# First attention layer of a two-layer MoE transformer: everything up to the rotated heads as one stage, and two modulation rows moved

### Which function is being tuned?

```python
shift1, scale1, gate1, shift2, scale2, gate2 = split(silu(c) @ ada_w[i] + ada_b[i], 6)   # 1024 -> 6 x 1024, for c and c_ctx
u  = rms_norm(h, norm_mix_pre[i]) * (1 + scale1) + shift1        # 512 tokens x 1024
p  = u @ w_in                                                    # 1024 -> 1184
q_mla      = rms_norm(p[:, 0:256], q_norm) @ w_q_up              # 256 -> 768  (8 heads of 64 + 32)
k_nope, v  = rms_norm(p[:, 256:384], kv_norm) @ w_kv_up          # 128 -> 1024 (8 heads of 64 + 64)
k_pe       = p[:, 384:416]                                       # shared by the 8 heads
gq, gk, gv = p[:, 416:1184]                                      # 8 + 2 + 2 heads of 64
gq, gk     = rms_norm per head, with gains                       # rotary embedding on q_pe, k_pe, gq, gk (latents only)
o = concat(attention(q_mla, k_mla, v), attention(gq, gk, gv)) @ w_out
h = h + gate1 * rms_norm(o);  v = rms_norm(h) * (1 + scale2) + shift2;  h = h + gate2 * rms_norm(moe(v))
```

### What was edited?

The stages 1 to 4 and the first block of stage 5 become one block, `front`. What differs from before:

- `scale` and `shift` are not read back from DRAM: TensorE multiplies a 2 x 128 selection (ones times a row of the identity) with the finished row (`spread`, L949), which puts the row into all 128 partitions, and ScalarE and VectorE copy it out. The rows are still stored.
- Biases 0 and 1 are issued ahead of `x`, and `ada_w` chunk 3 ahead of the first store. The `w_in` chunks follow in the same loop on SP, each once a product has freed its slot.
- The first projection chunk is taken tile by tile behind the transposes (`turn`, L959). The latents of tile t are normed on ScalarE and VectorE once its first chunk is out (`latents`), and turned behind the second chunk's products. The grouped heads are normed and rotated by VectorE from the third chunk on. `q_up` and `kv_up` run tile by tile.
- All projection outputs are copied out by ScalarE, `k_heads` directly from the accumulators. There are six accumulator banks for them.
- The zeros of the padded keys are written by GpSimd at the start.
- Rows 4 and 5 go to the attentions: the first makes 4 to 9, the second 10 to 15, six each. Their places are behind the items 5k+3.
- In `product` the groups of the row before are added before the new chunk is waited for.

```diff
-            first, rows = self.modulation(0, 4), self.modulation(4, 2)
-            self.first_rows(first)
...
-                gqa_rows = self.modulation(11, 5, banks=(3,))
+                    self.front(self.modulation(0, 4), proj, q, kv, kz, o, uT, kf)
+                    self.mla_heads(q, kv, kf, o, s2)
...
+                gqa_rows = self.modulation(10, 6, banks=(3,))
...
-            row_after = {5 * k + 4: k for k in range(rows.count)} if rows else {}
+            row_after = {5 * k + 3: k for k in range(rows.count)} if rows else {}
...
+                def _(sp):
...
+                    self.stream.load(sp, rows.at[0] + WSLOTS, 0)
+                    rows.load_first(sp)
+                    for t in range(NT):
...
+                    for i in range(rows.count):
+                        self.stream.load(sp, rows.at[i] + 1 + WSLOTS, 0)
+                        rows.store(sp, i)
+                        if i + rows.SLOTS < rows.count:
+                            rows.load_bias(sp, i + rows.SLOTS)
...
+                def _(pe):
...
+                    def spread(n):
+                        pe.wait_ge(rows.s_row, n + 1)
...
+                        for g in range(2):
+                            mm = pe.matmul(ps[:, 2 * (n % 2) + g, :], select[:, g, :], rows.rows[:, n % rows.SLOTS, :], start=True, stop=True)
...
+                    for t in range(NT):
+                        turn(t)
+                        if t:
+                            project("in0", 0, t - 1)
+                    project("in0", 0, NT - 1)
+                    for t in range(NT):
+                        project("in1", 0, t)
+                        turn_latents(t)
+                    for t in range(NT):
+                        project("in2", 0, t)
+                    for name, half, t in items[3 * NT:]:
+                        project(name, half, t)
...
+                def _(act):
...
+                    for i in range(3):
+                        rows.part_out(act, i)
+                        rows.row_out(act, i)
+                        if i:
+                            spread_out(i - 1)
+                    act.wait_ge(s_const, 16)
+                    act.wait_ge(s_in, 16 * NT)
+                    for t in range(NT):
+                        self.inverse_rms(chain, act, self.h[:, t, :], junk[:], ss[:, t, 2:3], r[:, t, 2:3], D).then_inc(s_r, 1)
+                    rows.part_out(act, 3)
+                    spread_out(2)
+                    rows.row_out(act, 3)
+                    spread_out(3)
```

More of the change, by code:

```diff
@@ L296, in product @@
         mm.then_inc(self.s_mm, 1)
-        if i and len(self.banks) > 1:
+    def product(self, pe, i):
+        if i:
             self.add_groups(pe, i - 1)
+        self.multiply(pe, i)
         if i == self.count - 1:
@@ L412, in build @@
             self.clear_semaphores()
[L417 to L465, removed]
     def rows_stored(self, sp, layer, ffn, parts):
@@ L1013, in latents @@
         H10 = GH + GKV
[L1014 to L1020 removed]
+        TB, WB, BANKS = 0, 2, 6
@@ new lines, in front @@
+        items = [(f"in{j}", 0, t) for j in range(3) for t in range(NT)]
+        items += [(w, half, t) for t in range(NT) for w in ("q_up", "kv_up") for half in range(2)]
+        item = {x: k for k, x in enumerate(items)}
+        s_pj = self.sem(None, "projected")
+        at = {}
+        for j in range(3):
+            at[f"in{j}"] = self.stream.enter(a["att_w_in"][0][:, 512 * j:min(512 * (j + 1), ATT_IN)], KC, min(512, ATT_IN - 512 * j), s_pj, item[f"in{j}", 0, NT - 1] + 1)
+        at["q_up"] = self.stream.enter(a["mla_w_q_up"][0], 2, MH * QK, s_pj, item["q_up", 1, NT - 1] + 1)
@@ new lines, in front @@
+        at["kv_up"] = self.stream.enter(a["mla_w_kv_up"][0], 1, MH * (NOPE + MV), s_pj, item["kv_up", 1, NT - 1] + 1)
+        with ExitStack() as st:
+            cT = self.sb(st, "cT", [P, 2, KC])
+            select = self.sb(st, "select", [2, 2, P])
+            work = self.sb(st, "scale_shift", [P, 4 * D])
+            shift, scale = (work[:, i * 2 * D:(i + 1) * 2 * D].rearrange("p (g d) -> p g d", g=2) for i in range(2))
+            lat = work[:, 0:NT * (QLORA + KVLORA)].rearrange("p (t d) -> p t d", t=NT)
+            latT = work[:, 3 * 512:6 * 512].rearrange("p (c q) -> p c q", c=3)
+            junk = self.sb(st, "squares", [P, D])
+            head_squares = [junk[:, D - H10 * GD:], work[:, 6 * 512:6 * 512 + H10 * GD]]
+            tmp = self.sb(st, "swapped", [P, H10 * GD])
@@ new lines, in _ @@
+                    dve.wait_ge(s_const, 16)
+                    for g in range(2):
+                        dve.tensor_scalar(select[:, g, :], self.k("ones")[0:2, :], self.k("ident")[0:2, g:g + 1], None, ALU.mult).then_inc(s_sel, 1)
+                    for n in range(4):
+                        spread_out(n)
+                    dve.wait_ge(s_bd, 4)
+                    dve.wait_ge(s_ba, 4)
+                    norm(0)
+                    for t in range(1, NT):
+                        norm(t)
+                        turned(t - 1)
@@ new lines, in _ @@
+                    head_sums(0)
+                    for t in range(NT):
+                        if t + 1 < NT:
+                            head_sums(t + 1)
+                        norm_heads(t)
+                    for t in range(NL):
+                        dve.wait_ge(s_out, item["q_up", 1, t] + 1)
+                        qpe = q[:, t, :].rearrange("p (h d) -> p h d", h=MH)[:, :, NOPE:]
+                        chain(self.rope(chain, dve, qpe, tmp, ROPE, t))
+                    dve.wait_ge(s_kz, 1)
```

375 lines of the change are left out of this document (206 added, 169 removed).

### What did one profiled run look like?

One profiled execution on the slowest core, in us unless ns is written; L12 is line 12 of the kernel. 1 busy time (PEld: TensorE's weight loads), 2 busy tenths in 40 slices (PEclk: granted clock), 3 DMA queues, 4 the chain that ended last, 5 costly groups with the idle time before them and its releaser, 6 DMA issues. The chain is left out here.

```text
span 2286.1 us, 24465 instructions
## 1 busy us (share of the span) xinstructions
PE 1791.4 (78%) x7176; PEld 863.4 (38%) x7176; DVE 752.4 (33%) x2448; ACT 437.0 (19%) x963; POOL 296.6 (13%) x416
## 2 busy tenths in 40 slices
PE   2674989978999999999947995575868777876871
PEld 0242655444444444444414443333433322322320
DVE  0215343354333333333326424343332212221214
ACT  2112545211111111111112113212101111111111
POOL 2100112001122211112100000022011111111110
PEclk8796999979999999999978997676879988988986
DMA  6400534306699999999976200244259999999995
GB/s 224 168 23 7 183 112 137 156 19 242 242 411 407 412 388 395 381 400 387 377 297 233 110 4 9 108 150 137 89 230 410 385 392 401 399 399 401 390 386 199
DMA packets 137149, 582.99 MB, mean 255 GB/s; under 512 B 27520, under 2 KB 29440, under 8 KB 84096
## 3 DMA queue, kind: packets, MB, share of 16 engines
q1 hardware_dynamic: 112736, 531.85, 58.9%
q0 software_dynamic: 24352, 50.38, 5.7%
HBM read 572.09 MB, written 47.81 MB: 271 GB/s over the span
## 5 line engine op out<-in xcount | busy, mean ns | idle before, releaser
L1588 PE MATMUL ps<-ring,x_T 128*128 128x512 f32 x576 | 267.0, 618 | 14.0 <-DMA ring<-in_exp_w_up 12.1
L1591 PE MATMUL ps<-ring_more,x_T 128*64 128x512 f32 x512 | 226.5, 595 | 1.4 <-DMA ring_last<-in_exp_w_up 1.4
L1591 PE MATMUL ps<-ring_last,x_T 128*64 128x512 f32 x512 | 226.6, 595 | 0.0
L1591 PE MATMUL ps<-ring,x_T 128*64 128x512 f32 x480 | 132.8, 715 | 112.7 <-DMA ring<-in_exp_w_up 112.7
L1709 DVE TENSOR_TENSOR hidden<-silu,ps 128x256 f32<-128x256 f32 x83 | 34.9, 421 | 422.7 <-ACT silu L1777 422.7
L1588 PEld LDWEIGHTS ps<-ring,x_T 128*128 128x128 f32 x576 | 110.4, 197 | 142.8 <-issue 142.7
L1777 ACT ACTIVATE silu<-ps 128x256 f32<-128x256 f32 x83 | 31.9, 385 | 690.4 <-PE ps L1591 435.4
L1519 POOL TENSOR_TENSOR held<-const 128x1 f32<-128x1 f32 x172 | 33.8, 198 | 915.7 <-ACT y L1823 874.3
L1823 ACT ACTIVATE y<-ps 128x512 f32<-128x512 f32 x166 | 90.1, 594 | 251.8 <-PE ps L1613 146.2
L1610 PE MATMUL ps<-ring,hidden_T 128*128 128x512 f32 x288 | 129.7, 593 | 0.0
L1713 DVE COPY hidden_T<-ps 128x256 f32<-128x256 f32 x83 | 35.2, 424 | 263.9 <-PE ps L1598 263.9
(11 more groups left out here) (358 smaller groups left out, 2493.5 us busy)
## 6 DMA issues: line engine op xcount, KB each, us to landing
ring<-in_exp_w_gate SPq DMA_DIRECT2D x64, 1024.0 KB, 11.0
ring<-in_exp_w_up SPq DMA_DIRECT2D x64, 1024.0 KB, 16.1
ring<-in_exp_w_down SPq DMA_DIRECT2D x64, 1024.0 KB, 22.5
ring<-in_ada_w SPq DMA_DIRECT2D x24, 2048.0 KB, 9.4
ring_more<-in_exp_w_gate SPq DMA_DIRECT2D x32, 1024.0 KB, 10.7
ring_more<-in_exp_w_up SPq DMA_DIRECT2D x32, 1024.0 KB, 18.8
ring_more<-in_exp_w_down SPq DMA_DIRECT2D x32, 1024.0 KB, 7.3
ring_last<-in_exp_w_gate SPq DMA_DIRECT2D x32, 1024.0 KB, 15.2
```

The source lines that it names most:

```text
L1588: mm = pe.matmul(ps[:, GUB, :], xT[:, of.j, c, :], gu[of.quarters[0]][:, c, :, :], start=(c == 0), stop=(c == KC - 1))
L1591: mm = pe.matmul(ps[halves[h], GUB, :], xT[:, of.j, c, halves[h]], gu[q][:, c, :, :], start=(c == 0), stop=(c == KC - 1))
```

### What were the times without the change?

| | us |
|---|---|
| median of 3 runs | 2287.41 (2281.23 to 2292.68) |
| the profiled execution | 2287.94 |
| its span | 2286.1 |
| TensorE busy in the span | 1791.4 |
| VectorE, ScalarE, GpSimd busy | 752.4, 437.0, 296.6 |

### What was predicted before the run?

About 130 us of the front outside the projection fill no engine, and the change overlaps these; TensorE bounds the attentions. -82.2 - 2.2 + 3.65 + 3.65 + 7.2 + 2.2 = -67.7, from 2287.9 to 2220 us; range 2207 to 2236.

### Faster or slower?

Change in run time: -2.8%.

| | before | after |
|---|---|---|
| median, lowest to highest (4 runs each) | 2287.15 us (2281.23 to 2292.68) | 2219.45 us (2218.83 to 2225.25) |
| ratio of after to before, 95% interval | | 0.9715 (0.9691 to 0.9739) |
| profiled execution, its span | 2287.9, 2286.1 | 2219.43, 2217.6 |
| mean granted clock of TensorE | 0.886 | 0.897 |

The change takes 2.9% off. 2220 was forecast and 2219.45 came, but the working behind it is not right in every step: up to the first expert product the kernel gained 62.5 us where 67.7 were forecast, 5.2 less (3.3 of them in the front), and the stages behind it, which the change doesn't touch, gave 6.0 us by themselves.

A forecast was written before the change was run, and what follows sets the result against it.

The forecast's parts named there:

- Part 3: First projection product to heads' transposes: TensorE bounds, 86.9 us with 2.2 for cold start; transposes at 144.2, -82.2.
- Part 1: Start of the kernel to the first norm: the norm starts at 48, bounds 44 to 52.
- The slower front: Rival: tiles wait, norm at 52 or later, or ScalarE holds the banks; 5 to 20 us more, 2232; chance 0.22.
- The store behind the chunk: In the front, row 0's small store waits for chunk 3 ahead of it: 31.4 + 1.6 = 33.
- Part 2: Norm to the first projection product: first product at 55.5, 7.5 us after the norm.
- The transposes' clock: Transposes of heads, before partly at the lower level, gain from shorter idling ahead: -2.2 us (0 to -2.4).
- Part 4: Rows 4 and 5, moved to the attentions, cost TensorE +3.65 us in each.
- Part 5: End of the second attention: the later last row delays the output chunks, +7.2 us, plus +2.2 for a cold start.
- the late chunks cost nothing: Rival at the output product: chunks land sooner or SP gets there earlier; -77, 2211; chance 0.12.
- The cold start behind it: Output product after 8.7 us of idle TensorE: lower clock costs +2.2 us (0 to 2.5).
- What follows moves along: After the output product: same work in the same order, moving along with no change of its own.
- The rival with the clock at the lower level throughout: TensorE, fed tile by tile, stays at the lower level through the front: +15, 2303; chance 0.02.

The follow-up runs named there:

- rows_earlier: The changed kernel with the rows of both attentions behind items 4k+3 instead of 5k+3: 2212.22 us, ratio 0.9664.
- the rows alone: The kernel before with only rows 4 and 5 moved to the attentions, nothing else of the change: 2285.86 us, ratio 0.9992.

### Why was the prediction right, and where it was not?

- **Part 3, TensorE as the bound from the first product on: right.** It has no gap from that product at 61.18 to its end at 146.25. That is 85.1 us against 86.9 forecast; the cold start cost about 1 us and not 2.2. ScalarE with all copies, and VectorE, stayed under it.
- **Part 1, the norm at 48: wrong, 53.74.** The step that failed is the price of TensorE's small steps. In after three terms make the miss. For row 1 the working counted the spread's copy (0.7) and not the spread, which took 3.78 and stands ahead of the rms on ScalarE: 3.1 us. The last sum was priced at 1.02, its full-clock row, and took 1.87. For the last row's two spreads it took 2, the low end of its own "0.5 to 1.0, at the lower level double"; they took 3.77, the high end. The three make 3.1 + 0.85 + 1.8 = 5.7, the whole miss. The last two stand in all three traces of this front (1.87, and 3.77 or 3.78); the first belongs to the execution. In `rows_earlier` row 1's spread took 2.58 and the rms started at 32.66, 1.1 before the forecast; there it was row 2's spread that took 3.77 and held the last sum for 1.6, and the norm came at 51.14. The slower front was a rival ("the norm at 52 or later", 5 to 20 us): its condition came true in two of the three traces, its size did not, as the front gave 3.3 us less than forecast.
- **The store behind the chunk: it waits, but 1.6 us less than priced.** The store was forecast to land at 33, 1.6 behind the chunk. Where it was the last to arrive, `row_out(2)` ran at 31.62 and 31.94 after waits of 4.42 and 7.34 us for it; in `rows_earlier` it ran at 31.69 and row 3's product, released by the chunk, at 31.95. So the store, issued at about 22.6, landed with the chunk. In after the copy ran at 32.69, behind TensorE's late sum. The Trainium skill, "DMA: Bandwidth & Descriptors", "Queues, rings and completion order", says that completion is not first-in-first-out for an issuing engine; read as small transfers overtaking it would have the copy at 30 or before, and these waits show that the store gained next to nothing on the chunk here.
- **Part 2, 7.5 us from norm to product: right, 7.4.** A turn took 1.97 and 1.94 instead of 1.58 in it.
- **The transposes' clock: right.** The heads' transposes take 8.11 instead of 10.29, -2.2 as forecast, at a clock of 1.00 instead of 0.78.
- **Part 4, the rows: 3.65 each was forecast, 4.15 and 4.1 measured.** The sum, the wait and the product are 1.02, 0.77 to 0.86 and 1.96, some 3.8; where the rest goes was not traced.
- **Part 5, the last row's place: right in mechanism and size.** 7.2 forecast, 6.9 measured; the wait was 7.12. Both experiments that move the issue take it away, so the rival "the late chunks cost nothing" is refuted. The cold start behind it was 2.2 forecast (0 to 2.5); in this trace twelve products took 693 ns instead of 444, 3.0 us more. The stage took 3.3 us more than before, but it scatters from 132.7 to 137.0 over the traces, so by the stage alone that term is not known to better than 2 us.
- **"What follows moves along": right in the mean, not in one trace.** The unchanged rest was 6.0 us shorter in after than in before. Without that, 2287.9 - 62.5 = 2225 would have come, inside the range but 5 above the forecast. That 2220 was met so closely is luck of two misses of opposite sign.
- **The rival with the clock at the lower level throughout** didn't come: 0.98 and 1.00 from 61.2 on.

### What carries over to other kernels?

When an order is made tighter, look at what TensorE does in the new gaps. Short sums and spreads between waits can run at the lower clock (here 1.87 against 1.02 us, 3.77 against 1.98, and for the same spread one or the other from execution to execution), so price them at both, and count whom they hold on the engine that copies them out. Work moved out of a stage that isn't bound into one that is can cost as much as it frees (the rows alone: 18 us earlier at the heads, nothing at the end). And the time at which a weight chunk is issued behind a store is a term of its own: moving the last row by four items, from behind item 24 to behind item 28, cost 7 us, and taking the chunks ahead of the store removed that wait. Last, trace the unchanged part of a kernel more than once before a small shift of a landmark is put down to an edit.

### What was not expected of the hardware?

- In after TensorE stood at the lower level from 22.74 to 39.10, though it was busy for 15.64 of these 16.36 us (columns as in the earlier trace rows):

```profile
22.74:39.10 16.36, 15.64 (x42) 3.60 (x42) 1.38 (x2) 4.42 (x9) 7.86 (x7) 0.50 1.05 411
```

  The level rose near the end of row 3's product and was down again for the steps behind the gaps of 2.38, 3.40 and 3.36 us, at 43.93, 49.20 and 56.34. A spread, whose operands have two partitions, took 3.77 for four records, 0.94 each. The Trainium skill, "TensorE: Matmul & The Clock Gate", "HAM oscillation", has a TensorE that waits between bursts start each one cold; the three steps agree, the stretch before 39.10 had no such waits, and why it stayed at the lower level is open.
- A stage of light TensorE work takes either of two lengths (73.6 to 74.4 or 81.0 to 81.2 us, once 77.6 between), which makes up to 7.6 us of the total between executions of nearly the same program. Below some 8 us, changes of this kernel are told apart by landmarks ahead of it, not by the total, and these carry the front's own 2.6 us.
- Four broadcasts of stored rows, two each for scale and shift, took 8.0 us from the issue of the first at 44.10 to the last landing at 52.12. The last row's spread at the lower level and its copy took 4.5 (45.05 to 49.59); the other three rows had been spread by then.
